# Adjacent token halves in the seven-product projection, bias heads spread over groups, two buffers for the S5 coefficients and another order of S5's first loads

## The chip, the cores and the metric

The kernel runs on one core of a Trainium2 chip. The metric is device microseconds of one execution; lower is better. TensorE (PE) multiplies, VectorE (DVE), ScalarE (ACT) and GpSimd (POOL) do elementwise work, and SyncE (SP) only issues transfers. ACT and POOL issue some transfers too.

## The reference, cut to what matters

The whole reference is two transformer-like blocks of float32 work on 2048 tokens of width 1024. The change touches only the head of the first block:

```python
h = rms_norm(x, norm_gain[l])                    # x: 2048 x 1024
proj = jnp.einsum('bsd,de->bse', h, w_in[l])
q, k, v, z_attn, u_ssm, z_ssm, g = jnp.split(proj, SPLITS, axis=-1)
g_attn, g_ssm = jnp.split(g + b_gate[l], N_BRANCHES, axis=-1)
# ... windowed attention with a bias table: bias = rel_table[t5_bucket(rel)]
y = s5_bidirectional(u_ssm, ...)                 # state space model, 32 groups of 16 channels
# ... sigmoid(g_attn) and sigmoid(g_ssm) gate the two branches
```

The columns `u_ssm` (512) and `g` (2048) of `proj`, 2560 in all, are what the seven-product stage computes. `s5_bidirectional` needs matrices built from its parameters: powers of the complex eigenvalues, input and output matrices, and rotation tables.

## The kernel before, in words

Each engine runs a program written out by hand. Waits are on semaphores; an `at(...)` names the event that has to have come. An engine executes its program strictly in order. SP's program is one queue of transfers, and a wait of SP holds up everything behind it.

**Normalization.** The 16 tiles of x (128 tokens each) are loaded by SP in `sp_norm` in the order of the table `XP`. ACT sums squares (`ac_norm_squares(a, j)`, four tiles for each j), DVE turns sums into factors and scales three of the four tiles of a quarter (`ve_norm_rows`), POOL scales the fourth (`po_norm`, L264), PE transposes (`te_norm`, eight banks for each quarter j of 512 tokens), and ACT and DVE copy the banks to `hT` (`ac_norm_out`, `ve_norm_out`). The quarters are handled in the order 0, 2, 1, 3 (`ORDER4`).

**Seven products.** The 2560 columns go in 20 groups q (`SQ` = 20). Groups 0 to 9 work on token set c = 0 and groups 10 to 19 on c = 1. Each group multiplies a 2 by 2 block matrix of weights (two column blocks of 128, two halves of the 1024 rows) with a 2 by 2 block of tokens (two halves of 512 tokens) by Winograd's form of Strassen's method: seven products P1 to P7 in place of eight. A product is four matmul instructions of 128x512, which the profile shows as eight. `tok(c, half)` says which tokens are the halves: 512c and 1024 + 512c, so set c = 0 is made of quarters 0 and 2. DVE forms the sums of the weights (`ve_st_sums`: S1 to S4, four operations for each group), of the tokens (`ve_st_T1` to `ve_st_T4`, 16 operations for each c) and of the results (u2, u3, c22, c12, c21). ACT copies P1 out (`ac_st_p1`), and writes results: columns of u to the DRAM tensor `ud`, gates through tanh and a scaling to `sgd` (`ac_st_out`, four transfers for each group). It also issues the load of the weights for group q + 2 (`ac_st_load`). Results pass through four SBUF tiles `OUTS`.

PE's order in a group is P1, P5, P6, P7, P2, P3, P4. P3 waits for DVE's c22 of the same group, P2 for ACT's copy of P1, and P7 for c12 of the group before. PSUM banks 0 to 5 go round, 6 and 7 serve side work.

**Side work on DVE.** `ve_side(v, s)` runs at 40 places, s = 2q before c12 of group q and s = 2q + 1 behind c21. Places 2 to 7 hold the scalar parameters of S5 (`ve_prm_angle`, `_coef`, `_powers`, `_turns` with 6 and then 5 rounds). The table `MAT_AT` gives for each of eight quadruples of S5 groups (q4) the place where `ve_mat` starts; it takes three places: step 0 scales the loaded coefficients and makes half of the input matrices, step 1 half of the output matrices, step 2 the other halves. `LAG_AT` is worked out from `MAT_AT` and says behind which group PE, ACT and DVE make the lag blocks. `sp_mat` loads the coefficients `BC` (one buffer, L917) only when the matrices of the quadruple before are stored, and then stores the new ones to `pwd` (L920 to L923). From the event "turns" on POOL builds the rotation tables (`po_rot`).

**Bias.** `te_bias_row` makes one row for each head, `sp_bias` spreads it by a round through DRAM, and `te_bias(t, half)` multiplies four heads with a reversing matrix into banks 6 and 7 in turn. ACT copies each out in `ac_bias`. Half 0 stands behind group 2 and half 1 behind group 3; head h waits for the copy of head h - 2.

**Start of S5.** `sp_ug` (L638) loads the u columns back as `Ug` in 32 transfers, eight for each of four blocks m. Behind it `sp_s5` loads the matrices of S5 groups 0 to 2 (`sp_s5_pw`, L1076), two rotation tables (`sp_s5_rot`, L1082) and lag blocks (`sp_s5_blocks`, L1091). On PE `te_s5_first` (two transposes) waits for the first matrix, a projection tile (L144, 16 matmuls) follows, then `te_s5_states` (L1122) which needs `Ug`; DVE's `ve_s5_states` needs the rotation table.

## Time and profile before

| | us |
|---|---|
| median of 3 runs | 3585.02 |
| lowest and highest | 3581.27 and 3585.95 |
| the profiled execution, its own time | 3582.12 |
| its span, first to last instruction | 3580.4 |
| PE busy | 3385.9 (95%) |
| DVE / POOL / ACT busy | 1815.7 / 1128.6 / 1037.8 |

A row of a timeline merges neighbouring instructions of a line: where it starts, how long from its first start to its last end, the engine, the line and the count, and in brackets how long the engine stood idle before it and what ended that. Only idle time of the engine that bounds a stretch costs anything. Times in the rows are from the span's start.

### The profile page before, as it was taken

How to read it: one execution, taken by the hardware profiler on the slowest of the kernel's cores; microseconds unless marked ns; L12 is line 12 of the kernel's file. 1: busy time of each engine (PE TensorE's matmuls, PEld its weight loads, DVE VectorE, ACT ScalarE, POOL GpSimd, SP SyncE). 2: the span in 40 equal slices, each digit the busy share in tenths (PEclk: the TensorE clock that was granted, in tenths of full speed). 3: DMA queues.
4: the chain of work that ended last, by engine and by line, in shares of the span. 5: the costliest groups of instructions: out<-in, count | busy, mean ns of one | idle time of the engine just before them, and what ended most of it. 6: DMA issues, size and time to landing. Idle time of an engine off the chain costs nothing.

```text
span 3580.4 us, 32518 instructions
## 1 busy us (share of the span) xinstructions
PE 3385.9 (95%) x10992; PEld 1720.9 (48%) x10992; DVE 1815.7 (51%) x4030; ACT 1037.8 (29%) x2567; POOL 1128.6 (32%) x1493
## 2 busy tenths in 40 slices
PE   6899897799999999999999999999999996999998
PEld 3344343455544644444444444555665443444443
DVE  6777664565455475334555556754454554222222
ACT  3222122222210262002234445743332222222222
POOL 1077776730000294000000000765561101334442
PEclk9899999899999999999999999999999998999999
DMA  3234446655445112223231000000102225978885
GB/s 144 97 128 140 151 145 196 170 179 151 136 164 183 65 36 83 82 82 118 73 106 36 24 9 15 1 1 1 71 8 89 101 94 194 351 202 258 260 251 139
DMA packets 146122, 423.61 MB, mean 118 GB/s; under 512 B 37717, under 2 KB 69333, under 8 KB 129790
## 3 DMA queue, kind: packets, MB, share of 16 engines
q1 hardware_dynamic: 85100, 222.22, 18.5%
q0 software_dynamic: 31392, 153.50, 13.8%
q10 hardware_dynamic: 29456, 45.73, 3.8%
q8 instruction: 90, 1.47, 0.2%
q14 instruction: 84, 0.69, 0.1%
HBM read 354.96 MB, written 121.62 MB: 133 GB/s over the span
## 4 chain that ended last, share of the span: by engine, by line
PE 81%; DVE 11%; ACT 3%; DMA 3%; issue 1%; POOL 1%; SPq 0%; ACTq 0%; DVEq 0%; POOLq 0%
PE pst L144 55%; PE pst L376 8%; PE pst L149 6%; DVE arena L166 6%; PE pst L2588 3%; PE pst L2683 3%; PE pst L2591 2%; PE pst L1646 1%; PE pst L1561 1%; DVE arena L169 1%; PE pst L1122 1%; DVE arena L172 1%; ACT arena L155 1%; DMA arena<-rotd 1%; ACT arena L1587 0%
## 5 line engine op out<-in xcount | busy, mean ns | idle before, releaser
L144 PE MATMUL pst<-arena 128*128 128x512 f32 (+5 forms) x5290 | 2141.5, 561 | 34.0 <-ACT arena L154 17.7
L144 PEld LDWEIGHTS pst<-arena 128*128 128x128 f32 (+1 forms) x5290 | 972.0, 191 | 1052.3 <-issue 993.1
L376 PE MATMUL pst<-arena 128*128 128x512 f32 x1120 | 499.0, 605 | 22.5 <-DVE arena L166 21.4
L166 DVE TENSOR_TENSOR arena<-arena 128x512 f32<-128x512 f32 (+9 forms) x903 | 447.0, 496 | 63.7 <-ACT arena L2629 20.1
L166 POOL TENSOR_TENSOR arena<-arena 128x4 f32<-128x4 f32 (+7 forms) x784 | 428.4, 546 | 81.1 <-DVE arena L2392 20.7
L149 PE MATMUL pst<-arena 128*128 128x128 f32 x2080 | 310.8, 281 | 80.5 <-DMA arena<-pwd 30.5
L149 PEld LDWEIGHTS pst<-arena 128*128 128x128 f32 x2080 | 244.6, 143 | 255.6 <-issue 148.1
L376 PEld LDWEIGHTS pst<-arena 128*128 128x128 f32 x1120 | 215.6, 195 | 294.5 <-issue 261.3
L1614 POOL TENSOR_SCALAR arena<-arena 128x384 f32<-128x384 f32 (+1 forms) x128 | 151.5, 1203 | 471.3 <-DVE arena L1606 469.9
L155 ACT ACTIVATE arena<-pst,arena 128x128 f32<-128x128 f32 (+1 forms) x630 | 232.9, 467 | 129.7 <-PE pst L149 127.2
L2572 POOL TENSOR_SCALAR arena<-arena 128x512 f32<-128x512 f32 (+3 forms) x160 | 218.9, 1389 | 146.7 <-DVE arena L166 137.0
L169 DVE TENSOR_SCALAR arena<-arena 128x1 f32<-128x1 f32 (+9 forms) x605 | 164.2, 271 | 125.1 <-ACT arena L2087 39.9
L172 DVE SCALAR_TENSOR_TENSOR arena<-arena 128x512 f32<-128x512 f32 (+4 forms) x441 | 198.6, 450 | 37.0 <-ACT arena L2091 19.4
L175 ACT ACTIVATE arena<-arena 128x1024 f32<-128x1024 f32 x64 | 67.6, 1057 | 502.9 <-DVE arena L1868 350.1
L154 ACT ACTIVATE arena<-pst 128x512 f32<-128x512 f32 (+4 forms) x242 | 121.3, 510 | 313.5 <-PE pst L149 134.8
L172 DVE SCALAR_TENSOR_TENSOR arena<-arena,pst 128x256 f32<-128x256 f32 x96 | 43.3, 451 | 327.0 <-ACT arena L3313 325.3
L166 DVE TENSOR_TENSOR arena<-pst,arena 128x512 f32<-128x512 f32 (+2 forms) x156 | 103.3, 662 | 179.6 <-PE pst L376 106.0
L1993 POOL MEMSET arena<- 128x256 f32 x1 | 0.3, 311 | 476.8 <-ACT arena L155 476.8
L160 DVE COPY arena<-pst 128x512 f32<-128x512 f32 (+2 forms) x202 | 108.7, 545 | 79.1 <-PE pst L149 35.1
L2607 DVE TENSOR_REDUCE arena<-pst 128x2 f32<-128x1024 f32 (+2 forms) x80 | 85.3, 1066 | 114.2 <-PE pst L2591 113.1
L2683 PE MATMUL pst<-arena 128*128 128x256 f32 (+1 forms) x576 | 141.4, 368 | 1.2 <-DVE arena L160 1.2
L2623 ACT ACTIVATE arena<-pst,arena 128x512 f32<-128x512 f32 (+3 forms) x160 | 98.3, 619 | 144.8 <-DVE arena L2607 143.3
(217 smaller groups left out, 2410.4 us busy)
## 6 DMA issues: line engine op xcount, KB each, us to landing
arena<-in_w_ada SPq DMA_DIRECT2D x48, 512.0 KB, 4.6
arena<-in_w_ug ACTq DMA_DIRECT2D x18, 1024.0 KB, 5.8
sgd<-arena ACTq DMA_DIRECT2D x64, 256.0 KB, 2.5
rotd<-arena POOLq DMA_DIRECT2D x32, 512.0 KB, 4.1
arena<-rotd SPq DMA_DIRECT2D x32, 512.0 KB, 4.6
arena<-sgd SPq DMA_DIRECT2D x16, 1024.0 KB, 7.4
arena<-pwd SPq DMA_DIRECT2D x32, 416.0 KB, 5.7
arena<-in_x SPq DMA_DIRECT2D x20, 512.0 KB, 4.4
```

What stands on the lines that cost most here:

```text
L144: x = t.do.matmul(o, l, r, start=(i == 0), stop=(i == len(pairs) - 1))
L149: x = t.do.transpose(o, i, ident[0:i.shape[0], 0:i.shape[0]])
L154: return a.do.activation(o, i, ACT.Copy)
L155: return a.do.activation(o, i, ACT.Identity, bias=0.0 if bias is None else bias, scale=1.0 if scale is None else scale)
L160: return v.do.tensor_copy(o, i)
L166: own(v, s).tensor_tensor(o, a, b, op).then_inc(*inc(s, *event))
L169: own(v, s).tensor_scalar(o, a, s1, s2, o1, o2).then_inc(*inc(s, *event))
L172: own(v, s).scalar_tensor_tensor(out=o, in0=a, scalar=sc, in1=b, op0=o1, op1=o2).then_inc(*inc(s, *event))
L376: x = t.do.matmul(st_bank(q, i), left[:, k, :], right[:, k, :], start=(name in FIRST and k == 0), stop=(k == 3), skip_group_check=name != ...
L1614: p.do.tensor_scalar(P_x, P_x, es[:, c:c + 1], None, MUL).then_inc(*inc("win_po", *(["P", j] if x == 3 else [])))
L2572: p.do.tensor_scalar(P_x, P_x, ff[:, r % 4, x, c:c + 1], None, MUL).then_inc(*inc("mla_po", "P", n, x))
L2683: last_ = t.do.matmul(bank(6 + x)[:, w], V2[:, 2 * hp + x, j, :], PT2[n % 4][:, 256 * l:256 * l + 256][:, w], start=(j == 0), stop=(j == 2 ...
```

## The change

1. **Tokens.** `tok(c, half)` becomes 1024c + 512 half: set 0 is the first 1024 tokens (quarters 0 and 1), set 1 the rest. Only quarters 0 and 1 are needed for groups 0 to 9. Quarter 1 is transposed behind P1 and P2 of group 0 and P1 of group 1; quarters 2 and 3 are transposed two banks at a time in groups 1 and 2, and ACT alone copies them out. POOL scales tiles 7 to 15, nine of them instead of three; DVE makes the factors of tiles 8 to 15 at once (`ve_norm_scales`) behind T3. T4 of set 0 moves ahead of u2 of group 0. The tiles of x have other places in SBUF and are loaded in eight transfers, and the weights of group 1 are loaded ahead of the last three.
2. **Outputs.** The two halves lie side by side, so a group writes two tiles of 1024 (`PAIR`) with two transfers of 512 KB instead of four of 256 KB. For gates ACT issues them (tanh on C11 from PSUM, on the other half from SBUF, one scaling of 1024). The u columns (groups 0, 1, 10, 11) are stored by SP (`sp_st_u`). c22 and c21 of a group now wait for the second tile's store of the group before, c12 and C11 for the first tile's.
3. **Bias.** The eight heads are spread over groups 4 and 5, one behind P6, P7, P3 and P4 each; the row is made behind group 2.
4. **Coefficients.** `BCs` has two buffers; the load for q4 + 2 is issued right behind the stores of q4. `MAT_AT` becomes [8, 12, 15, 20, 23, 27, 30, 33] (before [8, 11, 15, 18, 22, 25, 29, 32]); `LAG_AT` follows as [6, 8, 9, 12, 13, 15, 17, 18] (before [6, 7, 9, 11, 13, 14, 16, 18]).
5. **S5's loads.** SP issues eight loads of `Ug` (m = 0), the matrices of groups 0 to 2, the lag blocks, `Ug` m = 1 and 2, two rotation tables, and last `Ug` m = 3.

```diff
-MAT_AT = [8, 11, 15, 18, 22, 25, 29, 32]
+MAT_AT = [8, 12, 15, 20, 23, 27, 30, 33]
...
-            return slice(1024 * half + 512 * c, 1024 * half + 512 * c + 512)
+            return slice(1024 * c + 512 * half, 1024 * c + 512 * half + 512)
...
             tt(v, "st_ve", u3, st_bank(q, 3), u2, ADD, "u3", q)
-            v.wait_ge(*at("st_pg0", "st", q - 1))
-            tt(v, "st_ve", st_out(q, 0), st_in(q, st_bank(q, 1)), st_in(q, u3), ADD, "c22", q)
+            v.wait_ge(*st_stored(q - 1, 1))
+            tt(v, "st_ve", st_out(q, 1, 1), st_in(q, st_bank(q, 1)), st_in(q, u3), ADD, "c22", q)
...
         def te_st(t):
             te_norm_first(t)
+            te_st_product(t, 0, "P1")
+            te_st_product(t, 0, "P2")
+            te_st_product(t, 1, "P1")
+            te_norm(t, 1, 0, 8)
+            te_st_product(t, 1, "P2")
             for q in range(SQ):
-                te_st_product(t, q, "P1")
-                if q == 0:
-                    te_st_product(t, q, "P2")
-                    te_norm(t, 2, 0, 8)
-                if q == 1:
-                    te_norm(t, 3, 0, 2)
+                if q > 1:
+                    te_st_product(t, q, "P1")
                 te_st_product(t, q, "P5")
-                if q == 1:
-                    te_norm(t, 3, 2, 4)
                 te_st_product(t, q, "P6")
-                if q < 2:
-                    te_norm(t, (1, 3)[q], (0, 4)[q], (2, 6)[q])
+                if q in (1, 2):
+                    te_norm(t, q + 1, 0, 2)
+                if q in (4, 5):
+                    te_bias(t, 4 * q - 16)
                 te_st_product(t, q, "P7")
...
         def sp_mat(s):
+            s.wait_ge(*at("prm_ve", "turns"))
+            sp_mat_load(s, 0)
+            sp_mat_load(s, 1)
             for q4 in range(8):
-                s.wait_ge(*at("prm_ve", "turns"))
-                pw_stored(s, q4 - 1)
-                s.do.dma_start(BC.rearrange("p a b c -> p (a b c)"), T["bc"][q4]).then_inc(*dma("ld_bc", "bc", q4))
...
         def sp_s5(s):
+            sp_ug(s, 0)
             for g in range(3):
                 sp_s5_pw(s, g)
-                if g < 2:
-                    sp_s5_rot(s, g)
             sp_s5_blocks(s, 0)
+            sp_ug(s, 1)
+            sp_ug(s, 2)
+            sp_s5_rot(s, 0)
+            sp_s5_rot(s, 1)
+            sp_ug(s, 3)
```

How the instructions stand at three places. PE at the opening, behind the first 32 transposes, before. L149 are transposes, 128x512 matmuls the products (four for each).

```order
L376 MATMUL pst<-arena 128x512 x8
L149 MATMUL pst<-arena 128x128 x32
L376 MATMUL pst<-arena 128x512 x8
L149 MATMUL pst<-arena 128x128 x8
L376 MATMUL pst<-arena 128x512 x4
```

The same place in the changed kernel:

```order
L382 MATMUL pst<-arena 128x512 x12
L149 MATMUL pst<-arena 128x128 x32
L382 MATMUL pst<-arena 128x512 x32
L149 MATMUL pst<-arena 128x128 x8
L382 MATMUL pst<-arena 128x512 x4
```

Three products stand ahead of the second 32 transposes instead of two, and eight behind them instead of two. On DVE, behind T3 of set 0 (the last four of the x6), before. The 128x4 rows are `rsqrt`, L257 the scaling of three tiles of x, L162 a copy to `hT`.

```order
L166 TENSOR_TENSOR arena<-arena 128x512 x6
L169 TENSOR_SCALAR arena<-arena 128x4 x4
L166 TENSOR_TENSOR arena<-arena 128x4 x2
L172 SCALAR_TENSOR_TENSOR arena<-arena 128x4
...
L257 TENSOR_SCALAR arena<-arena 128x1024 x3
L166 TENSOR_TENSOR arena<-pst,arena 128x512
L162 TENSOR_SCALAR arena<-pst,arena 128x512
L166 TENSOR_TENSOR arena<-pst,arena 128x512 x2
```

And now, where the x4 are T4 of set 0 and the three behind it u2, u3 and c22 of group 0:

```order
L166 TENSOR_TENSOR arena<-arena 128x512 x6
L169 TENSOR_SCALAR arena<-arena 128x8 x4
L166 TENSOR_TENSOR arena<-arena 128x8 x2
L172 SCALAR_TENSOR_TENSOR arena<-arena 128x8
...
L166 TENSOR_TENSOR arena<-arena 128x512 x4
L166 TENSOR_TENSOR arena<-pst,arena 128x512 x2
L166 TENSOR_TENSOR arena<-pst,arena 128x8x64
L166 TENSOR_TENSOR arena<-arena 128x512 x4
```

The scaling of three tiles and the copies to `hT` are gone from this place. PE at the bias (L144, 128x384), before:

```order
L144 MATMUL pst<-arena 8x512
L376 MATMUL pst<-arena 128x512 x28
L144 MATMUL pst<-arena 128x384 x4
L376 MATMUL pst<-arena 128x512 x28
L144 MATMUL pst<-arena 128x384 x4
L376 MATMUL pst<-arena 128x512 x84
```

And now:

```order
L144 MATMUL pst<-arena 8x512
L382 MATMUL pst<-arena 128x512 x40
L144 MATMUL pst<-arena 128x384
L382 MATMUL pst<-arena 128x512 x4
L144 MATMUL pst<-arena 128x384
L382 MATMUL pst<-arena 128x512 x8
```

The two bursts of four heads became single heads with one or more products between them. SP at the start of S5, before:

```order
L930 DMA hkd<-arena 16x4x240 x2
L638 DMA arena<-ud 16x8x256 x32
L1076 DMA arena<-pwd 128x832
L1082 DMA arena<-rotd 128x1024
L1076 DMA arena<-pwd 128x832
L1082 DMA arena<-rotd 128x1024
L1076 DMA arena<-pwd 128x832
L1091 DMA arena<-hkd 16x4x128 x8
L884 DMA zsd<-arena 128x512
```

And now:

```order
L959 DMA hkd<-arena 16x4x240 x2
L658 DMA arena<-ud 16x8x256 x8
L1105 DMA arena<-pwd 128x832 x3
L1120 DMA arena<-hkd 16x4x128 x8
L658 DMA arena<-ud 16x8x256 x16
L1111 DMA arena<-rotd 128x1024 x2
L658 DMA arena<-ud 16x8x256 x8
L904 DMA zsd<-arena 128x512
```

Eight of the 32 loads of `Ug` stand ahead of the first matrix instead of all, and 24 ahead of the first rotation table.

## Rows read from the trace of the kernel before

**Rows 1.** Stretches of the core: busy us of each engine, PEclk, DMA share, GB/s

```profile
178.00:608.50 430.50, 409.84 (x1025) 183.66 (x1023) 289.33 (x415) 92.85 (x145) 329.77 (x620) 0.97 0.44 146
608.50:655.80 47.30, 11.84 (x30) 5.84 (x29) 8.91 (x11) 6.37 (x10) 25.67 (x57) 0.64 0.86 230
```

**Rows 2.** Timeline of PE in the opening

```profile
26.34 3.70 PE L376 MATMUL pst<-arena 128*128 128x512 f32 x8 [0.69 <-ACT arena L154]
30.78 3.69 PE L149 MATMUL pst<-arena 128*128 128x128 f32 x32 [0.74 <-POOL arena L264]
50.13 1.94 PE L149 MATMUL pst<-arena 128*128 128x128 f32 x8 [8.14 <-POOL arena L264]
101.53 1.02 PE L144 MATMUL pst<-arena 33*8 33x512 f32 x2
102.48 24.30 PE L376 MATMUL pst<-arena 128*128 128x512 f32 x56
```

**Rows 3.** Timelines of DVE and POOL in the opening

```profile
39.27 4.39 DVE L166 TENSOR_TENSOR arena<-arena 128x512 f32<-128x512 f32 x6
57.32 1.80 DVE L166 TENSOR_TENSOR arena<-pst,arena 128x512 f32<-128x512 f32 x2 [4.46 <-PE pst L376]
26.87 3.77 POOL L264 TENSOR_SCALAR arena<-arena 128x1024 f32<-128x1024 f32 x1 [24.97 <-DVE arena L172]
```

**Rows 4.** Timeline of PE at the bias

```profile
126.61 1.45 PE L144 MATMUL pst<-arena 128*128 128x384 f32 x4
132.27 2.92 PE L144 MATMUL pst<-arena 128*128 128x384 f32 x4 [4.20 <-ACT arena L154]
134.99 25.42 PE L376 MATMUL pst<-arena 128*128 128x512 f32 x56
175.25 2.93 PE L144 MATMUL pst<-arena 128*128 128x384 f32 x4 [13.54 <-ACT arena L154]
```

**Rows 5.** Timeline of DVE in groups 3 and 4

```profile
151.74 2.87 DVE L166 TENSOR_TENSOR arena<-arena 128x512 f32<-128x512 f32 x4
188.69 0.69 DVE L166 TENSOR_TENSOR arena<-pst,arena 128x512 f32<-128x512 f32 x1 [5.90 <-PE pst L376]
199.06 10.43 DVE L166 TENSOR_TENSOR arena<-arena 128x128 f32<-128x128 f32 x9
```

**Rows 6.** Timelines of PE and DVE: the waits of groups 6, 10 and 13

```profile
250.99 10.06 PE L376 MATMUL pst<-arena 128*128 128x512 f32 x16 [7.41 <-DVE arena L166]
363.10 32.66 PE L376 MATMUL pst<-arena 128*128 128x512 f32 x72 [6.54 <-DVE arena L166]
445.38 10.14 PE L376 MATMUL pst<-arena 128*128 128x512 f32 x16 [6.38 <-DVE arena L166]
...
481.54 1.92 PE L940 MATMUL pst<-arena 128*16 128x128 f32 x16
...
240.81 2.62 DVE L169 TENSOR_SCALAR arena<-arena 128x128 f32<-128x128 f32 x3 [10.51 <-DMA arena<-in_bc]
437.96 0.87 DVE L169 TENSOR_SCALAR arena<-arena 128x128 f32<-128x128 f32 x3 [12.02 <-DMA arena<-in_bc]
```

**Rows 7.** Timelines of SP, PE and DVE at the start of S5

```profile
601.50 26.06 SPq L638 DMA_DIRECT2D arena<-ud  x32
637.93 0.69 PE L149 MATMUL pst<-arena 128*128 128x128 f32 x2 [29.43 <-DMA arena<-pwd]
...
650.13 0.68 DVE L1140 TENSOR_TENSOR arena<-pst,arena 128x512 f32<-128x512 f32 x1
...
655.78 4.32 PE L144 MATMUL pst<-arena 128*128 128x256 f32 x10 [4.54 <-DVE arena L1155]
```

**Rows 8.** Transfers issued from 600 to 640 us: count, size, median us to landing

```profile
arena<-rotd SPq DMA_DIRECT2D x2, 512.0 KB, 11.9
```

**Rows 9.** The page's transfers: stores of 512 KB

```profile
rotd<-arena POOLq DMA_DIRECT2D x32, 512.0 KB, 4.1
```

**Rows 10.** Tile `sgd`: landing of its 64 stores of 256 KB

```profile
DMA to landing us min/median/max: 2.0/2.5/9.5
```

More of the change, by code:

```diff
@@ L307, in build, with p1 @@
         TS = [reg(64 + 8 * i, 4, 512) for i in range(4)]
-        OUTS = [reg(96 + 2 * i, 512) for i in range(4)]
-        p1, u2, u3 = reg(104, 512), reg(106, 512), reg(108, 512)
+        PAIR = [reg(96 + 4 * i, 1024) for i in range(2)]
+        u2, u3 = reg(106, 512), reg(108, 512)
+        def p1(q):
+            return reg(205 if q == 1 else 104, 512)
         FIRST = {"P1": 0, "P5": 1, "P6": 2, "P7": 3}
@@ new lines, in ac_st_p1, with ac_st_C11 @@
+            if q > 1:
+                a.wait_ge(*at("st_ve", "u2", q - 1))
+            acopy(a, p1(q), st_bank(q, 0)).then_inc(*inc("st_ac", "p1", q))
+        def ac_st_C11(a, q):
+            a.wait_ge(*at("st_pe", "P2", q))
+            a.wait_ge(*st_stored(q - 1, 0))
+            o, i = st_out(q, 0, 0), 2 * (q % SP_) - UT
+            if i < 0:
+                acopy(a, o, st_in(q, st_bank(q, 0))).then_inc(*inc("st_ac", "C11", q))
+                return
+            a.wait_ge(*at("prm_ve", "bgc"))
+            a.do.activation(o, st_bank(q, 0), ACT.Tanh, scale=0.5, bias=bgc[:, i:i + 1]).then_inc(*inc("st_ac", "C11", q))
@@ new lines, in ac_st_gate @@
+        def ac_st_gate(a, q, i):
+            gi, c = 2 * (q % SP_) + i - UT, q // SP_
+            if gi < 0:
+                return
+            o = PAIR[i]
+            if i == 0:
+                a.wait_ge(*at("st_ve", "c12", q))
+            else:
+                a.wait_ge(*at("st_ve", "c22", q))
+                a.wait_ge(*at("st_ve", "c21", q))
+            a.wait_ge(*at("prm_ve", "bgc"))
+            x = o if i else st_out(q, 0, 1)
+            own(a, "st_ac").activation(x, x, ACT.Tanh, scale=0.5, bias=bgc[:, gi:gi + 1]).then_inc(*inc("st_ac"))
+            own(a, "st_ac").activation(o, o, ACT.Copy, scale=0.5, bias=0.5).then_inc(*inc("st_ac", "half", q, i))
+            a.wait_ge(*at("st_ac", "half", q, i))
+            a.do.dma_start(sgd[gi][:, c * 1024:(c + 1) * 1024], o).then_inc(*dma(f"st_pg{i}", "st", q))
@@ L476, in ac_st_load, with sp_st_u @@
+        def sp_st_u(s, q, i):
+            n, c = 2 * (q % SP_) + i, q // SP_
+            if i == 0:
+                s.wait_ge(*at("st_ac", "C11", q))
+                s.wait_ge(*at("st_ve", "c12", q))
+            else:
+                s.wait_ge(*at("st_ve", "c21", q))
+            s.do.dma_start(ud[n * 128:n * 128 + 128, :, c * 128:c * 128 + 128],
+                           PAIR[i].rearrange("p (t n) -> p t n", t=8)).then_inc(*dma(f"st_ud{i}", "st", q))
         def ac_st_load(a, q):
@@ L655, in sp_bias @@
             s.do.dma_start(nsk, T["sink"]).then_inc(*dma("ld_par", "nsk"))
+            for q in range(2):
+                for i in range(2):
+                    sp_st_u(s, q, i)
             s.wait_ge(*at("side_ac", "brow"))
@@ L672, in te_bias_row, with te_bias @@
             mm(t, bank(6)[0:8, :], [(tab[0:33, :], oh[0:33, :])]).then_inc(*inc("side_pe", "brow"))
-        def te_bias(t, half):
+        def te_bias(t, h):
             t.wait_ge(*at("ld_bias", "biasR"))
             t.wait_ge(*at("bias_po", "rid"))
-            for h in range(4 * half, 4 * half + 4):
-                t.wait_ge(*(at("side_ac", "bias", h - 2) if h >= 2 else hT_evac(3, 7)))
-                mm(t, bank(6 + h % 2)[:, 0:384], [(rid, biasR[:, h, :])]).then_inc(*inc("side_pe", "bias", h))
+            t.wait_ge(*(at("side_ac", "bias", h - 2) if h > 1 else hT_evac(3, 7)))
+            mm(t, bank(6 + h % 2)[:, 0:384], [(rid, biasR[:, h, :])]).then_inc(*inc("side_pe", "bias", h))
         def ac_bias_row(a):
@@ L966, in ve_mat @@
             c8_ = slice(8 * q4, 8 * q4 + 8)
-            B1, B2, C1, C2 = (BC[:, k, :, :] for k in range(4))
+            B1, B2, C1, C2 = (BCs[q4 % 2][:, k, :, :] for k in range(4))
             CAs, b1, b2, x2 = CA2[q4 % 2], b1s[q4 % 2], Bb[:, 0, :, :], Bb[:, 1, :, :]
@@ L978, in ve_mat @@
                 v.wait_ge(*at("side_pe", "H", q4 - 2))
-                if q4 == 1:
-                    v.wait_ge(*at("side_pe", "bias", 7))
                 tt(v, q, b1, B1, cr, MUL)
@@ L989, in ve_mat @@
             if step == 1:
+                if q4 == 1:
+                    v.wait_ge(*at("side_pe", "bias", 7))
                 ve_mat_outputs(v, q4, 0)
@@ L1186, in sp_s5_channels @@
             s.wait_ge(*at("s5_pe", "y", 8 * m - 1))
-            for j in range(4):
-                s.wait_ge(*at(f"st_pg{j}", "st", SQ - 1))
+            for i in range(2):
+                s.wait_ge(*st_stored(SQ - 1, i))
             s.do.dma_start(yT[m][p:p + 16], ytd[g].rearrange("(t c) n -> c t n", t=8)).then_inc(*dma("ld_yT", "yT", g))
```

255 lines of the change are left out of this document (117 added, 138 removed).

## The prediction

> **What bounds the kernel now.** I read the stretches first. From 178.0 to 608.5 us the core is in groups 4 to 19 of the seven-product stage: PE is busy for 409.8 of 430.5 us, DVE for 289.3. From 608.5 to 655.8 PE works for 11.8 of 47.3 us while the transfer engines are 0.86 busy [rows 1]. So PE sets the pace, and what can be won are its gaps and the slow clock behind them. The timelines of PE show four kinds. In the opening it waits 8.14 us for POOL's scaled tile [rows 2]; at the bias it waits 4.20 and 13.54 us for ACT's copies [rows 4]; in groups 6, 10 and 13 it waits 7.41, 6.54 and 6.38 us for DVE [rows 6]; at the start of S5 it waits 29.43 us for the first matrix [rows 7]. A full group at the high clock takes 24.15 us (56 matmuls of 0.431; the row's 24.30 counts one more tail), a product 3.44, eight transposed banks 3.69 [rows 2]. I call the end of the last product E; before, E is 608.5.
>
> **Opening, to the end of group 2 (before: 126.6).** P2 of group 0 ends at 30.0 as before. P1 of group 1 follows (33.5) and hides POOL's tile, which is ready at 26.87 + 3.77 = 30.6 [rows 3]. Eight banks with 0.6 for the copies that free them: 37.8. P2 of group 1: 41.2. P5, P6, P7 of group 0: 51.5. P3 needs c22 of group 0, and DVE is late: T3 ended at 43.7 before [rows 3] and now does about 2 later, because the quarter is transposed 2 to 3 us later. Then come `rsqrt` (2.6: from the x6 row's end, 43.7, to POOL's start, 50.13 - 0.1 - 3.77), T4 (4 x 0.73), u2 (0.7), u3 and c22 (1.80, rows 3): 54.1. That is a wait of 2.6. Four products (P3, P4, P5, P6) with no wait: 67.9. POOL's tiles 8 to 11 start at about 48.8 and take 4 x 3.77 = 15.1: ready at 63.9, 4 us ahead of need; tiles 12 to 15 are ready at 79, well ahead of group 2. P7, P3, P4 and eight banks, with 1.1 for c22 (four banks stood there before, now two): 82.9. Group 2 is 24.15 + 3.7 for the last eight banks + 1.0 for the bias row [rows 2] + 0.5 for ACT's last copy: 112.2. **Gain 14.4**, ends 10 (if the 2.6 brings the low clock) and 16 (no waits).
>
> **Bias and groups 3 to 5 (before: 126.6 to 226.3, three groups later).** Removed: 4.20 + 13.54 of waits, 1.45 + 2.92 twice for the matmuls, 1.1 of slow clock in the group behind (25.42 against 24.30) [rows 4]: 27.6, or 27.3 from start to start. Added: eight heads at 0.36 = 2.9. But the 13.54 covered something. DVE finishes c22 of group 3 at 151.7 and works without a pause on sums, `turns` 6 rounds, c12, c21, `turns` 5 rounds until 188.69 - 5.90 = 182.8 [rows 5]: 31.1 us for one group, where PE needs 24.2. Without the burst DVE is late by: c22 of group 4 is ready 15.6 + 31.1 + 2.2 = 48.9 behind the start of group 3; PE could begin P3 of group 4 at 24.15 + 17.2 + 0.7 for two heads + 1.1 (ACT's copy of P1 queued behind the gates of group 3, which wait for the late c12 and c21) = 43.2. **A new wait of 5.7 us at P3 of group 4**, and 3 for the clock: the 7.41 is followed by 16 matmuls in 10.06 for 6.9 [rows 6]. The slow step 0 of group 4 (9 operations in 10.43 with POOL at work, rows 5) then fits: c12 of group 4 is due 10.6 into group 5 and comes 6 into it. Gain 27.3 - 2.9 - 1.1 - 5.7 - 3.0 = **14.6**, ends 10 and 22. End of group 5: 112.2 + 72.4 + 12.7 = 197.3.
>
> **Groups 6 to 19 (before: 226.3 to 608.5 = 382.2).** Fourteen groups are 338.1, eight lag blocks of 1.85 (the row of 1.92 less its tail, rows 6) are 14.8: 352.9. The rest, 29.3, is 20.6 of waits and 8.1 of slow clock behind them and rounding. Two of the three waits follow a wait of DVE for the coefficients (10.51 and 12.02, rows 6), which SP fetched only when the matrices before were stored; with two buffers that load is issued a quadruple ahead. What stays is the wait for the stores themselves, some 7 us from QA; where steps are adjacent (places 14/15, 22/23, 32/33) c12, c21 and nine operations cover about 5 of it. The third wait stands in group 10, behind group 9 with T1 to T4 and two matrix steps; the new table has none in group 9. The adjacent places give DVE about 19 us of side work where 17.5 fit, so I leave 1.3 for each of three: 4. **Gain 25.3**, ends 10 (POOL doubling a step at all three, 10.43 for some 5) and 29. E = 197.3 + 352.9 + 4 = 554.2. Two larger stores instead of four cost ACT nothing: two tanh and two scalings fewer, each of twice the length.
>
> A group's c22 now waits for the second tile's store of the group before. From c21: 1.1 tanh, 1.1 scaling, about 4.1 for 512 KB [rows 9] and 0.2 = 6.5; between c21 and c22 PE leaves 14.5. Free unless DVE is over 8 late.
>
> **Start of S5 (before: E to E + 47.3).** SP's 32 loads take from 601.5 to 627.6 [rows 7], and the matrix lands 10 us later (637.9). Now eight go ahead; the matrix is issued near E - 2.5 and lands near E + 3. Transposes, tile and states take PE until E + 16. But DVE then needs the rotation table, and 24 `Ug` loads and three matrices stand ahead of it: 3.15 + 1.28 + 0.26 MB, where before it was 4.19 + 0.43. The same bytes, with the engines full. Before, the table was issued at 628.2 and landed 11.9 later [rows 8], E + 31.6. I take E + 30 now, as 1 KB pieces are fewer. DVE needs 5.65 from there to the first gates (650.13 to 655.78, rows 7), so PE runs steadily from E + 35.6. **Gain 11.7**, ends 2 (table no earlier than DVE wanted it before) and 26 (table at E + 15).
> The Trainium skill ("DMA: Bandwidth & Descriptors", section "Issuing engines are not separate DMA queues") says that all transfers run on the same 16 engines and interleave, whoever issues them. By that rule the new order of loads moves no byte earlier in total, only the matrix before the rest; the row of a 0.86 busy stretch agrees.
>
> **Sum.** 14.4 + 14.6 + 25.3 + 11.7 = 66.0. The profiled execution took 3582.1: 3516.1. The median of the runs is 2.9 above it: **3519**. What lies behind S5 is PE at work and needs nothing that the shift could miss: POOL's rotation tables start 24 us earlier (turns) and run ahead of S5.
>
> **Rivals.**
> *A. Nothing uncovered, tables early.* DVE's side work of group 3 fits (it would have to be 6 us shorter) or the table lands by E + 20. Against it: 31.1 us of unbroken work, and equal bytes. 8.7 or 10 more: 3510, with both 3500.
> *B. The start of S5 stays.* PE waits for the table instead of the matrix and E + 47 stands. For it: equal bytes and full engines; against: the chain matrix, tile, table was serial and is now side by side. 3531.
> *C. DVE short in the middle.* POOL's operations stretch DVE's (10.43 for nine, rows 5), and every adjacent pair stalls PE for 5 and 3 of clock: 24 - 4 = 20 lost: 3539.
> The Trainium skill ("Trainium Architecture — The Big Picture", section "What this means for kernel authors") calls the port that DVE and GpSimd share an exclusive lock, not a split. The row of 10.43 agrees that DVE slows; no row says how often it will hit the steps where they now stand.
> *D. Slower.* The new loop c21, gate, store, c22 closes over 24 us: 2.2 + store + 0.9 + sums 2.9 + side work 6 + c12 and c21 1.4 = 13.4 + store. It decides from a store of 10.8 us; to lose all 66 over 17 groups it must be 3.9 longer, 14.7; at 16 it gives 3519 + 17 x 5.2 = 3607. Against: landings of 256 KB are 2.0 to 9.5 with a median of 2.5 [rows 10].
> *E. No net change.* The gain is given back behind S5, where a load or POOL's work would have to be tied to an absolute time: 3585.
>
> **How the numbers follow.** The forecast has 0.52, A 0.13, B 0.14, C 0.15, D 0.03, E 0.03. The range holds the forecast with A, B and most of C: 3498 to 3542. A difference below 0.2% (7 us) can't be told from none: faster 0.94, same 0.03, slower 0.03.
>
> **What would show it.** PE's timeline: group 2 ending near 112; one wait for DVE of 5 to 7 us at P3 of group 4 and none for ACT at the bias; no `in_bc` among what DVE waits for; E near 554; the first wait at S5 under 6 us and then one for the rotation table of 10 to 20 ahead of the first output; groups of S5 steady from about 590. Wrong would be: group 3 or 4 without a wait, waits of PE for stores (c22 late), more than 10 us of waits in groups 6 to 19, or a span behind S5 that differs by over 3 us.

## The result, and the profile after

| | before | after |
|---|---|---|
| median, us | 3584.75 (4 runs) | 3545.14 (4 runs) |
| lowest and highest | 3581.27 and 3585.95 | 3537.49 and 3549.83 |
| profiled execution, own time | 3582.12 | 3544.84 |
| its span | 3580.4 | 3543.1 |
| E, the end of the last product | 608.5 | 580.1 |
| first output of S5 | 655.78 | 615.98 |

The ratio is 0.9889, with a 95% interval of 0.987 to 0.9908: faster by 1.1%, 39.6 us. The forecast was 3519, so 26 of 66 us did not come, and the time lies 3 us above the range (3498 to 3542).

The gaps of PE in the changed kernel, opening to group 5 (to be laid beside [rows 2, 4]):

```profile
52.86 17.06 PE L382 MATMUL pst<-arena 128*128 128x512 f32 x32 [2.82 <-DVE arena L166]
...
76.19 3.70 PE L382 MATMUL pst<-arena 128*128 128x512 f32 x8 [1.09 <-DVE arena L166]
...
113.94 1.01 PE L144 MATMUL pst<-arena 33*8 33x512 f32 x2 [1.33 <-ACT arena L155]
114.88 11.43 PE L382 MATMUL pst<-arena 128*128 128x512 f32 x26
...
155.37 3.70 PE L382 MATMUL pst<-arena 128*128 128x512 f32 x8 [1.16 <-ACT arena L154]
163.80 5.91 PE L382 MATMUL pst<-arena 128*128 128x512 f32 x8 [4.73 <-DVE arena L166]
...
200.88 9.61 PE L382 MATMUL pst<-arena 128*128 128x512 f32 x22
```

The bracket is the idle time ahead of the row and what ended it. Up to 200.9 they stand where they were forecast: c22 of group 0, c22 of group 1, ACT's last copy, and P2 and P3 of group 4. The 8.14, 4.20 and 13.54 of before are gone. From group 6 to the start of S5:

```profile
269.62 7.13 PE L382 MATMUL pst<-arena 128*128 128x512 f32 x16 [1.29 <-DVE arena L166]
...
313.46 3.57 PE L969 MATMUL pst<-arena 128*16 128x128 f32 x16 [10.63 <-DVE arena L166]
...
508.27 5.40 PE L382 MATMUL pst<-arena 128*128 128x512 f32 x8 [1.96 <-ACT arena L154]
518.40 9.53 PE L382 MATMUL pst<-arena 128*128 128x512 f32 x16 [4.73 <-DVE arena L166]
...
583.70 0.44 PE L149 MATMUL pst<-arena 128*128 128x128 f32 x2 [3.60 <-DMA arena<-pwd]
...
615.98 3.81 PE L144 MATMUL pst<-arena 128*128 128x256 f32 x10 [19.58 <-DVE arena L1184]
```

The three waits for DVE of [rows 6] are gone too, but there are four others. L969 is the lag block (L940 before). A product of 128x512 x8 takes 3.70 at the high clock; the one that starts at 508.27 took 5.40, at a granted clock of 0.68. The stretches of the core, columns as in [rows 1]; the first row is the four products behind the wait of 2.82:

```profile
52.86:69.76 16.90, 16.90 (x33) 7.25 (x33) 7.60 (x8) 0.00 (x0) 16.90 (x6) 0.82 0.42 123
178.00:580.10 402.10, 383.48 (x968) 172.54 (x966) 271.70 (x371) 78.05 (x100) 302.77 (x569) 0.97 0.45 152
580.10:616.00 35.90, 11.24 (x29) 5.49 (x29) 8.23 (x11) 7.21 (x10) 20.61 (x41) 0.71 1.08 275
```

The gain by part, from the same milestones as the forecast:

| part | forecast | measured |
|---|---|---|
| opening, to the end of group 2 (126.6; now 114.9) | 14.4 | 11.7 |
| bias and groups 3 to 5 (99.7; now 86.0) | 14.6 | 13.7 |
| groups 6 to 19 (382.2; now 379.2) | 25.3 | 3.0 |
| start of S5 (E + 47.3; now E + 35.9) | 11.7 | 11.4 |
| behind the first output of S5 (2924.6; now 2927.1) | 0 | -2.5 |
| sum | 66.0 | 37.3 |

Every part but one came within 3 us of its forecast. Groups 6 to 19 missed theirs by 22.3. Fourteen groups and eight lag blocks are 352.9 without a wait; the measured 379.2 is that, plus 18.6 of waits (1.29 + 10.63 + 1.96 + 4.73), plus 7.7 of slow clock by difference.

**The wait of 10.63.** The third lag block (`te_lag(2)`, behind group 9 in both kernels) needs the sum of the second (`side_ve`, "H", 1), and `ve_lag(1)` stands at place 2 x `LAG_AT`[1] + 2. The new table moves it from place 16 to 18. DVE there, in the changed kernel:

```profile
292.57 1.49 DVE L166 TENSOR_TENSOR arena<-pst,arena 128x512 f32<-128x512 f32 x2 [2.63 <-PE pst L382]
294.16 18.60 DVE L166 TENSOR_TENSOR arena<-arena 128x512 f32<-128x512 f32 x17
312.86 0.21 DVE L166 TENSOR_TENSOR arena<-arena,pst 16x64 f32<-16x64 f32 x1
313.10 0.21 DVE L166 TENSOR_TENSOR arena<-arena 16x64 f32<-16x64 f32 x1
```

The 17 are T1 to T3 of set 1 (12), then the four weight sums of group 10, and the first small operation of the lag; the two 16x64 operations shown end it, and 0.15 later PE goes on. PE waits for 0.4 us of work that is queued behind 18.6.

**The waits of 1.96 and 4.73, at P2 and P3 of group 17.** (The expectations below call it group 16; the lag blocks of the trace count it as 17.) Places 32 and 33, before c12 and behind c21 of group 16, are adjacent:

```profile
488.77 12.04 DVE L166 TENSOR_TENSOR arena<-arena 16x64 f32<-16x64 f32 x10
500.73 1.48 DVE L166 TENSOR_TENSOR arena<-pst,arena 128x512 f32<-128x512 f32 x2
502.12 0.86 DVE L169 TENSOR_SCALAR arena<-arena 128x128 f32<-128x128 f32 x3
503.09 1.92 DVE L166 TENSOR_TENSOR arena<-arena 128x128 f32<-128x128 f32 x6
513.85 2.30 DVE L166 TENSOR_TENSOR arena<-arena 128x512 f32<-128x512 f32 x3 [8.85 <-DMA pwd<-arena]
```

The first row is the end of a lag sum and the nine matrix operations of place 32 (the row names only its first form). The second is c12 and c21 of group 16, held up by place 32 until the matrices were finished at 500.7. POOL was busy for 11.5 of the 12.7 us up to then, mostly on 128x512; experiment 2 shows what that cost. ACT's gates, and its copy of P1 of group 17 behind them, wait for these: 1.96 at P2. Then place 33 waits 8.85 for the store of the matrices, which landed 13.1 after they were finished, and c22 of group 17 stands behind: 4.73 at P3. The transfer engines were full in that stretch (a share of 1.01 from 508.3 to 513.7). Whether that made the store late was not tried.

### The profile page after: what moved, and what is told of

It is laid out like the page before. It is cut to its first block, busy times and chain, and to the rows that moved or that the text cites. A ratio compares the mean times of both kernels' runs of the same rounds, so it can differ in the third digit from the quotient of the medians.

```text
span 3543.1 us, 32439 instructions
## 1 busy us (share of the span) xinstructions
PE 3380.4 (95%) x10992; PEld 1717.4 (48%) x10992; DVE 1811.2 (51%) x4003; ACT 1029.2 (29%) x2527; POOL 1147.4 (32%) x1499
## 3 DMA queue, kind: packets, MB, share of 16 engines
q0 software_dynamic: 31392, 153.50, 13.9%
## 4 chain that ended last, share of the span: by engine, by line
PE 82%; DVE 9%; ACT 3%; DMA 2%; issue 1%; POOL 1%; SPq 1%; DVEq 0%; ACTq 0%; POOLq 0%
PE pst L144 54%; PE pst L382 10%; PE pst L149 5%; DVE arena L166 4%; PE pst L2619 3%; PE pst L2714 3%; PE pst L2622 2%; PE pst L1679 1%; DMA arena<-rotd 1%; PE pst L1594 1%; POOL arena L1647 1%; ACT arena L155 1%; DVE arena L169 1%; PE pst L1151 1%; DVE arena L172 1%
## 5 line engine op out<-in xcount | busy, mean ns | idle before, releaser
L144 PE MATMUL pst<-arena 128*128 128x512 f32 (+5 forms) x5290 | 2137.8, 560 | 33.9 <-DVE arena L1184 22.5
L144 PEld LDWEIGHTS pst<-arena 128*128 128x128 f32 (+1 forms) x5290 | 970.3, 191 | 1051.1 <-issue 1010.4
L382 PE MATMUL pst<-arena 128*128 128x512 f32 x1120 | 498.1, 604 | 18.6 <-DVE arena L166 14.7
L166 DVE TENSOR_TENSOR arena<-arena 128x512 f32<-128x512 f32 (+8 forms) x897 | 450.0, 503 | 73.1 <-ACT arena L2660 19.6
L149 PE MATMUL pst<-arena 128*128 128x128 f32 x2080 | 308.8, 280 | 42.5 <-DVE arena L256 15.1
L149 PEld LDWEIGHTS pst<-arena 128*128 128x128 f32 x2080 | 242.9, 142 | 217.4 <-issue 148.5
L155 ACT ACTIVATE arena<-pst,arena 128x128 f32<-128x128 f32 (+1 forms) x638 | 236.7, 468 | 138.3 <-PE pst L149 135.2
L169 DVE TENSOR_SCALAR arena<-arena 128x1 f32<-128x1 f32 (+10 forms) x601 | 164.4, 274 | 95.1 <-ACT arena L2118 39.9
```

The lines of the kernel that those rows point to most:

```text
L144: x = t.do.matmul(o, l, r, start=(i == 0), stop=(i == len(pairs) - 1))
L149: x = t.do.transpose(o, i, ident[0:i.shape[0], 0:i.shape[0]])
L155: return a.do.activation(o, i, ACT.Identity, bias=0.0 if bias is None else bias, scale=1.0 if scale is None else scale)
L166: own(v, s).tensor_tensor(o, a, b, op).then_inc(*inc(s, *event))
L169: own(v, s).tensor_scalar(o, a, s1, s2, o1, o2).then_inc(*inc(s, *event))
L382: x = t.do.matmul(st_bank(q, i), left[:, k, :], right[:, k, :], start=(name in FIRST and k == 0), stop=(k == 3), skip_group_check=name != ...
```

## The experiments

Each edit is made to the changed kernel, unless the text says otherwise. E stands with each time, since it is where the stage ends and is read from the same place of every trace (the start of the first row of S5 less the wait ahead of it). The kernel before took 3599.15 beside experiments 1 to 4 (one run, 12 to 14 above its medians elsewhere), 3585.16 beside 5 to 7 (one run) and 3587.35 (median of 9) beside 8 to 11. So times are compared within one of these sets, and across them only E. Experiments 8 and 9 are timed in five rounds, the others are single runs.

E has a scatter of its own: in the eight kernels that keep the change's places for the scalar work (the changed one and experiments 1 to 5, 9 and 10), group 6 begins between 200.2 and 202.9. From there to E it took, in us:

| kernel | group 6 to E |
|---|---|
| the changed kernel | 379.2 |
| 1, the lag later | 368.6 |
| 2, POOL late | 362.9 |
| 3, two buffers | 370.1 |
| 4, S5's loads only | 376.2 |
| 5 and 9, the old table | 359.7 and 359.5 |
| 8, old table, two buffers, other spread | 362.8 |
| 10, new table with 1 and 3 | 365.3 |
| 11, other spread alone | 376.5 |

Experiment 4 runs the changed kernel's program unaltered in this stretch. It has the wait of 10.63 again, behind 18.60 of DVE, and 1.92 and 4.10 in group 17. So the two waits are no accident of one profile, and differences below 3 us in this table say nothing.

**1. The third lag block one group later.**

```diff
         LAG_AT = [(m + 2) // 2 + 1 for m in MAT_AT]
+        LAG_AT[2] = 10
```

> The third lag block moves from behind group 9 to behind group 10; nothing else changes. Theory 'order': PE waited 10.63 us there because the block needs the second block's sum, which DVE makes only in group 9 behind the token sums T1 to T3. Then the wait goes, nothing replaces it (DVE idled 10.7 us right behind it), and E, the end of the last product (580.1 in the changed kernel), comes 10 to 13 us earlier; some of it could come back as a different wait in group 16. Rival 'DVE short': DVE's late c12 of group 9 holds P7 of group 10 instead, and E moves less than 4 us.

Measured: 3534.34, E 569.4, 10.7 earlier. PE's gaps:

```profile
309.67 23.47 PE L382 MATMUL pst<-arena 128*128 128x512 f32 x48 [4.11 <-DVE arena L166]
500.78 3.70 PE L382 MATMUL pst<-arena 128*128 128x512 f32 x8 [1.52 <-ACT arena L154]
508.42 8.83 PE L382 MATMUL pst<-arena 128*128 128x512 f32 x16 [3.94 <-DVE arena L166]
```

The wait ahead of the lag block is gone. Since DVE is as late as before, a wait of 4.11 takes its place at P5 of group 10, whose weight sum S1 stands behind T1 to T3 in the same block. So the lag's place was the dearest victim of the late DVE, not the only one, and the expectation that nothing would replace the wait was wrong. Of the 10.7 us, 6.5 are the wait that went less the wait that came; the rest is less slow clock behind it and smaller waits in groups 8 and 17.

**2. POOL's rotation tables begin only behind T3 of set 1.**

```diff
             p.wait_ge(*at("prm_ve", "turns"))
+            p.wait_ge(*at("st_ve", "T3", 1, 3))
```

> POOL begins the rotation tables only when T3 of set 1 is done (about 306 us instead of 161). Read only up to 320 us; later parts shift. Theory 'port': the 17 DVE operations ahead of c12 of group 9 took 18.60 us because POOL's long operations stood beside them. Without POOL they take 11.7 to 12.6, as the 16 in the kernel before (11.66), the wait of PE before the third lag block falls from 10.63 to 4 to 5, and matrix steps in groups 5 to 8 keep 4 to 5 us each. Rival: the operations are slow for another reason (transfers, PE reading); they stay at 17 or more.

Measured: 3536.28, E 565.7. The same 17 operations of DVE took 12.27 us, with POOL busy for 2.53 of these, and the wait at the lag block is 4.31:

```profile
307.56 3.36 PE L969 MATMUL pst<-arena 128*16 128x128 f32 x16 [4.31 <-DVE arena L166]
```

So of the 10.63 about 6.3 were DVE's slowness beside POOL, and 4.3 are left for the place of the lag's sum. What POOL does in that stretch decides, as the view by form of the block shows for the changed kernel (DVE first, then POOL; busy us and mean ns behind the bar):

```profile
L166 DVE TENSOR_TENSOR arena<-arena 128x512 f32<-128x512 f32 x16 | 17.4, 1088 | 1.2
...
L166 POOL TENSOR_TENSOR arena<-arena 128x512 f32<-128x512 f32 x6 | 8.7, 1442 | 0.5
L166 POOL TENSOR_TENSOR arena<-arena 128x256 f32<-128x256 f32 x6 | 5.9, 979 | 0.5
```

And for the same work in the kernel before (from 329.03, 16 of them in 11.66):

```profile
L166 DVE TENSOR_TENSOR arena<-arena 128x512 f32<-128x512 f32 x16 | 11.1, 692 | 0.6
...
L166 POOL TENSOR_TENSOR arena<-arena 128x16 f32<-128x16 f32 x6 | 3.9, 650 | 0.5
L166 POOL TENSOR_TENSOR arena<-arena 128x8 f32<-128x8 f32 x6 | 3.5, 578 | 0.5
L166 POOL TENSOR_TENSOR arena<-arena 128x32 f32<-128x32 f32 x5 | 3.3, 665 | 0.4
```

The stretches of the two blocks, first the kernel before, then the changed one:

```profile
329.03:340.69 11.66, 11.66 (x40) 5.66 (x39) 11.08 (x17) 2.67 (x4) 10.40 (x17) 1.00 0.61 209
```

```profile
294.16:312.76 18.60, 8.67 (x21) 3.54 (x19) 17.52 (x17) 0.69 (x1) 16.93 (x16) 0.88 0.21 77
```

POOL was busy for 10.40 of 11.66 and 16.93 of 18.60 us. Beside its narrow operations DVE's mean is 692 ns, no more than with POOL all but idle (12.27 for 17); beside 128x256 and 128x512 it is 1088. The transfer engines were busier in the quick block (0.61) than in the slow one (0.21), so they do not explain it. A table is built in widening steps from 128x4 to 128x512, so it is the phase of POOL's cycle at the block that matters. Behind 307 this kernel also moves the later phases, so its E does not price the first block alone. Place 32 shows a second one. The same ten operations that took 12.04 in the changed kernel took 7.02 here, the wait of 1.96 is gone, and 2.68 is left of the 4.73:

```profile
485.59 7.02 DVE L166 TENSOR_TENSOR arena<-arena 16x64 f32<-16x64 f32 x10
```

**3. Two buffers for the output matrices.** The wait for the last quadruple's store moves from step 0 to step 1.

```diff
-        BAs = reg(175.5, 4, 256)
+        BA2 = [reg(175.5, 4, 256), reg(110, 4, 256)]
...
-                pw_stored(v, q4 - 1)
+                if q4 == 1:
+                    v.wait_ge(*at("side_pe", "bias", 7))
+                pw_stored(v, q4 - 2)
                 ve_mat_inputs(v, q4, 0)
             if step == 1:
-                if q4 == 1:
-                    v.wait_ge(*at("side_pe", "bias", 7))
+                pw_stored(v, q4 - 1)
                 ve_mat_outputs(v, q4, 0)
```

The second buffer lies where bias data lay, so the wait for the last bias head moves from step 1 to step 0 of the second quadruple.

> The input matrices get a second buffer, so step 0 of a quadruple no longer waits for the stores of the quadruple before; step 1 does. Theory 'stores': the 8.85 us that DVE waited for pwd in group 16 go, and with them PE's 1.96 and 4.73 there and the slow clock behind them; E comes 8 to 11 us earlier. Rival 'DVE short': with 12.04 us for nine operations and the lag in the same group DVE is late anyway, and E moves less than 4.

Measured: 3528.43, E 570.3, 9.8 earlier:

```profile
311.32 3.20 PE L969 MATMUL pst<-arena 128*16 128x128 f32 x16 [10.48 <-DVE arena L166]
505.16 12.36 PE L382 MATMUL pst<-arena 128*128 128x512 f32 x24 [2.34 <-ACT arena L154]
```

DVE's wait for the store is gone, of PE's 6.69 in group 17 2.34 are left, and the 1.29 at 269.62 does not stand there either. What is left is a wait for ACT, whose gates still wait for the c12 that place 32 holds up (12.03 for its ten operations here). The other cause is untouched.

**4. Both rotation tables ahead of `Ug` 1 to 3.**

```diff
             sp_s5_blocks(s, 0)
-            sp_ug(s, 1)
-            sp_ug(s, 2)
             sp_s5_rot(s, 0)
             sp_s5_rot(s, 1)
+            sp_ug(s, 1)
+            sp_ug(s, 2)
```

> The two rotation tables are issued behind the lag blocks and ahead of Ug m = 1, 2 and 3, about 15 us earlier. Theory 'queue': the 19.58 us that PE waits ahead of S5's first output are the bytes of 16 Ug loads ahead of the table in SP's queue; the table lands 10 to 16 us earlier and the wait falls to 4 to 9. Rival 'engines full': the table shares the engines with the 2 MB of projection weights and the stores, and the wait falls by less than 5 us.

Measured: 3542.31, E 578.0. The first output of S5 comes at E + 25.5 instead of E + 35.9, but the fourth matrix is late:

```profile
603.51 4.61 PE L144 MATMUL pst<-arena 128*128 128x256 f32 x10 [6.12 <-DVE arena L1184]
624.69 0.69 PE L149 MATMUL pst<-arena 128*128 128x128 f32 x2 [5.62 <-DMA arena<-pwd]
```

SP in the same kernel:

```profile
582.04 28.25 SPq L658 DMA_DIRECT2D arena<-ud  x24
...
615.02 0.37 SPq L1111 DMA_DIRECT2D arena<-rotd  x1
```

The third rotation table and the fourth matrix are issued only behind 24 loads that take 28.25 us to issue. From E to the end it is 2962.6, against 2963.0 in the changed kernel, so no gain is seen behind the first output. One profile each can't exclude one: experiments 5 and 9 show two profiles of one kernel 7 us apart there.

**5. The old table in the changed kernel.**

```diff
-MAT_AT = [8, 12, 15, 20, 23, 27, 30, 33]
+MAT_AT = [8, 11, 15, 18, 22, 25, 29, 32]
```

> The changed kernel with the old table of places [8, 11, 15, 18, 22, 25, 29, 32] (lag blocks behind 6, 7, 9, 11, 13, 14, 16, 18); all else as changed. Theory 'table': the 10.63 us at the third lag block belong to the new table; they go (the second block's sum is made in group 8), and waits for stores come in group 5 or 6 and 13; E between 565 and 580. Rival: the loss in groups 6 to 19 comes from the pair stores or the faster pace itself, and a wait of the same 10 us appears elsewhere in groups 9 to 11 with E at 580 or later.

Measured: 3524.76, E 561.0, 19.1 earlier. All waits of PE in groups 6 to 19:

```profile
314.33 3.70 PE L382 MATMUL pst<-arena 128*128 128x512 f32 x8 [0.39 <-DVE arena L166]
321.24 29.43 PE L382 MATMUL pst<-arena 128*128 128x512 f32 x64 [3.21 <-ACT arena L154]
351.31 7.13 PE L382 MATMUL pst<-arena 128*128 128x512 f32 x16 [0.63 <-DVE arena L166]
```

E came out below the 565 that was expected at the least, and the waits for stores that were expected in groups 5, 6 and 13 are not there. It is 4.2 us of waits instead of 18.6, and only the second row shows a slow clock behind its wait (64 matmuls at 0.431 are 27.6). The same edit, timed in five rounds (experiment 9), confirms it. The new table of places, the one part of the change with no other work in it, cost about 20 us.

**6. S5's scalar work spread evenly, from place 3 on.**

```diff
-            if s == 4:
+            if s == 3:
                 ve_prm_coef(v)
-            if s == 5:
+            if s == 4:
                 ve_prm_powers(v)
+            if s == 5:
+                ve_prm_turns(v, 0, 4)
             if s == 6:
-                ve_prm_turns(v, 0, 6)
+                ve_prm_turns(v, 4, 8)
             if s == 7:
-                ve_prm_turns(v, 6, 11)
+                ve_prm_turns(v, 8, 11)
```

> DVE's parameter work moves up: coefficients to place 3, powers to place 4, the eleven rounds of turns in three pieces at places 5, 6 and 7. Theory 'uncovered': the new waits of PE in group 4 (1.16 for ACT, 4.73 for DVE, slow clock behind) exist because places 6 and 7 hold 27 us; they go, and the end of group 5 (200.9) comes 7 to 9 us earlier. Rival: the work is only moved, DVE is late in group 3 instead, and the end of group 5 moves less than 3.

Measured: 3545.82, E 578.8. Group 6 begins at 203.4, 2.5 later than in the changed kernel, so the rival held. The two waits of group 4 are gone, and a greater one stands ahead of the bias row:

```profile
121.86 1.86 PE L144 MATMUL pst<-arena 33*8 33x512 f32 x2 [10.15 <-ACT arena L155]
```

ACT in that kernel tells why (L155 copies the transposed tokens, L488 is the tanh of a gate that needs c12):

```profile
118.80 0.72 ACT L488 ACTIVATE arena<-arena 128x512 f32<-128x512 f32 x1 [10.54 <-DVE arena L166]
...
121.03 1.26 ACT L155 ACTIVATE arena<-pst,arena 128x512 f32<-128x512 f32 x2 [0.42 <-ACT arena L489]
```

The last two copies of quarter 3 stand behind the gate of group 2 on ACT, the gate waits for c12, and c12 now stands behind the powers (50 small operations) at place 4.

**7. The kernel before with the new order of S5's loads alone.** `sp_ug` is split by m as in the change and the calls follow its order.

> The kernel before with only the new order of S5's loads. The sum gave this part 11.7 us. Expected: E unchanged within 3 us, PE's 29.43 us wait for the matrix falls to 3 to 5, a wait of 16 to 22 for the rotation table takes its place, and PE runs steadily 10 to 13 us earlier relative to E (47.3 before). Rival 'nothing': steady work begins at E + 45 or later.

Measured: 3575.28, E 610.1, against 3585.16 of the kernel before beside it. The first matrix is waited for 3.81 instead of 29.43, and the first output comes at E + 34.0 instead of E + 47.3:

```profile
613.94 0.44 PE L149 MATMUL pst<-arena 128*128 128x128 f32 x2 [3.81 <-DMA arena<-pwd]
```

The term of 11.7 is shown alone: 13.3 at the first output, against 10 to 13 expected. From E to the end of the span it is 8.4 (2963.5 against 2971.9), with the same scatter of some 7 us upon it.

**8. The version that the causes point to:** the old table, two buffers for the output matrices (experiment 3), and the scalar work so that place 4 stays light.

```diff
-            if s == 4:
+            if s == 3:
                 ve_prm_coef(v)
+            if s == 4:
+                ve_prm_turns(v, 0, 2)
             if s == 5:
                 ve_prm_powers(v)
             if s == 6:
-                ve_prm_turns(v, 0, 6)
+                ve_prm_turns(v, 2, 7)
             if s == 7:
-                ve_prm_turns(v, 6, 11)
+                ve_prm_turns(v, 7, 11)
```

> The changed kernel with the old MAT_AT, two buffers BAs for the output matrices, and S5's scalar work spread otherwise: coef at place 3, two rounds of turns at place 4, powers at place 5, five rounds at 6 and four at 7. With the old table alone the last product ended at 561.0 and the time was 3524.8; what PE still waited for was 1.15 for ACT and 4.72 for DVE in group 4, with 2.5 of slow clock behind them. Theory (a round of turns is 2.5 us on DVE, so groups 3 and 4 carry 5 us less): both waits go, group 5 ends near 193 instead of 200.9, the last product near 553, time 3517, ratio to the kernel before 0.981. Rival (DVE's work is only shifted ahead, and ACT's copies of the last token quarters stand behind it as they did with powers at place 4): a wait for ACT of over 3 us before the bias row, time 3525 or more.

Measured: 3516.95, median of five (3515.83 to 3520.85); the ratio to the kernel before is 0.9806, 95% interval 0.9793 to 0.9819. That beats both kernels and fits the expectation. Groups 3 to 5 have one wait of 0.67:

```profile
157.15 3.70 PE L382 MATMUL pst<-arena 128*128 128x512 f32 x8 [0.67 <-DVE arena L166]
...
192.03 8.32 PE L382 MATMUL pst<-arena 128*128 128x512 f32 x19
```

Group 6 begins at 192.0 (200.9 in the changed kernel), and E is 554.8. From group 6 to E it is no shorter than the old table alone, with 7.0 us of waits instead of 4.2. So what it gained over experiment 9 stands ahead of group 6, and no gain from the second buffer is seen once the old table is in; no run has that buffer and the old table alone. DVE waits there 3.71 for a store of `ud` ahead of c22 of group 11, and PE 2.13 for that c22. The stretch behind, columns as in [rows 1], has a granted clock of 1.00:

```profile
195.00:554.80 359.80, 352.78 (x906) 158.84 (x904) 255.36 (x350) 74.48 (x94) 280.94 (x509) 1.00 0.46 161
```

**9. The old table alone, in rounds.**

> The changed kernel with the old MAT_AT and nothing else, timed in rounds. Theory (the new table is what lost the gain of groups 6 to 19; the single look gave 3524.8): 3521 to 3529, a ratio to the kernel before of 0.983 and 20 us below the changed kernel's median of 3545.1. Rival (the single look was a lucky phase of POOL's table cycle): the median comes out at 3535 or above.

Measured: 3526.33, median of five (3521.67 to 3533.03), ratio 0.9826, 95% interval 0.9813 to 0.984. Its interval does not touch that of the changed kernel (0.987 to 0.9908). E is 562.0 in this profile and 561.0 in experiment 5. The spans of the two profiles are 3531.3 and 3523.0, so the same kernel differs by 7 us behind E.

**10. The new table with both repairs:** experiments 1 and 3 together.

> The changed kernel with its new MAT_AT, the third lag sum moved to group 10, and two buffers BAs. Alone the first edit ended the stage 10.7 us sooner and the second 9.8. Theory (two separate causes, in groups 9 and 16, make up the loss): the last product ends near 580.1 - 10.7 - 9.8 = 559.6, time near 3518 to 3524, and PE waits less than 8 us in all in groups 6 to 19. Rival (each edit only moves DVE's lateness, as the new wait of 4.11 in group 10 of the first run hints): the last product ends at 565 to 570 and waits of 4 us or more stand in other groups.

Measured: 3529.9, E 567.7. That is 12.4 earlier than the changed kernel and not 20.5: the rival. Group 6 began 1.5 later in this profile; from there to E the two edits gained 13.9, where alone they gained 10.6 and 9.1. Of that shortfall of 5.8 up to 3 can be scatter; the rows show the rest: PE waits 8.7 in all here, against 18.6 in the changed kernel, 10.3 with the first edit and 13.2 with the second. PE's gaps, and DVE in group 17:

```profile
312.25 23.16 PE L382 MATMUL pst<-arena 128*128 128x512 f32 x48 [4.31 <-DVE arena L166]
503.04 3.70 PE L382 MATMUL pst<-arena 128*128 128x512 f32 x8 [1.51 <-ACT arena L154]
508.18 7.13 PE L382 MATMUL pst<-arena 128*128 128x512 f32 x16 [1.44 <-DVE arena L166]
...
507.43 0.69 DVE L166 TENSOR_TENSOR arena<-pst,arena 128x512 f32<-128x512 f32 x1 [2.87 <-DMA sgd<-arena]
```

The causes are not independent. DVE is late in group 9 wherever the lag stands, and PE meets it at the next thing it needs. Its load alone does not decide: with the old table DVE has two matrix steps more in group 9, and PE waits 4.2 in all. There the second block's sum is made a group earlier, and the token and weight sums took 15.66 for 16 beside another phase of POOL. In group 17 DVE, freed of one store, waits 2.87 for that of the gates. With the new table the repairs give back 12.4, where the old table gives back 19.1 with none.

**11. The scalar work of experiment 8 alone.**

> The changed kernel with the scalar work spread as coef 3, two rounds of turns 4, powers 5, five rounds 6, four rounds 7, and nothing else. Theory: the waits of 1.16 and 4.73 in group 4 go without the wait of 10.15 for ACT that powers at place 4 brought; group 5 ends near 193; the rest as it was, last product near 572, time near 3537. Rival (place 4 may hold no more than coef did, 5.5 us of rounds are as bad): a wait for ACT ahead of the bias row of more than 3 us, time 3542 or above.

Measured: 3533.93, E 569.1, 11.0 earlier (572 was expected). Group 6 begins at 192.6, so 8.3 of it is made in groups 3 to 5 as expected, and the wait ahead of the bias row is 0.61. The rest, 2.7, stands in the middle and is within the scatter; the block of DVE took 17.64 there instead of 18.60 and the lag block waited 9.67 instead of 10.63.

## Why the prediction was partly wrong

**Opening, 14.4 against 11.7.** Right in its waits. The wait at P3 of group 0 is 2.82 for 2.6, P1 of group 1 hides POOL's tile, and PE does not wait for a tile of POOL again. What the sum put at nothing, and named only as its low end, is the slow clock behind the 2.82: the four products took 16.9 for 13.8, at a granted clock of 0.82. P3 had begun 1.2 before the forecast (52.9 for 54.1): P2 of group 0 began 1.6 earlier than in the kernel before, which was not forecast and whose cause was not sought. So part of the nearness is luck. The bias row waited 1.33 for 0.5.

**Bias and groups 3 to 5, 14.6 against 13.7.** The new wait at P3 of group 4 was forecast at 5.7 with 1.1 for ACT's copy ahead of it; the rows have 4.73 and 1.16. P3 began 48.9 behind the start of group 3, as worked out for c22. The heads were mis-sized: the row of 1.45 holds four matmuls, and a head is two, so a head costs PE 0.65 (149.32 to 149.97) and not 0.36, 5.2 in all for 2.9. The smaller waits, and 2.5 of slow clock for 3.0, hid that, so the sum was near by luck. Experiment 11 shows the cause of the wait: 5 us less of `turns` in the two places and both waits fall to 0.66 in all.

**Groups 6 to 19, 25.3 against 3.0.** This is the step that failed, and in it two sentences. "The new table has none in group 9" looked at the matrix steps. It passed over `ve_lag(1)`, which the same table moves into group 9 behind T1 to T3, while its customer on PE did not move: 10.63 and its slow clock, where the sum had nothing. "I leave 1.3 for each of three: 4" took some 7 us from QA to the store's landing; it was 13.1 at places 32 and 33, and cost 6.69 with place 32 ahead of it, and its slow clock. In all the waits were 18.6 and the slow clock 7.7, where the sum had 4. At the other two adjacent pairs PE waited 1.29 (P3 of group 8, behind place 15) and nothing, as allowed for. With the old table the stage took 359.7 from group 6 to E (experiment 5), near the 356.9 that was forecast for the new one. (The split of 29.3 into 20.6 and 8.1 leaves 0.6 over; no later term uses it.) That the coefficients' second buffer removes the waits of [rows 6] was right, with either table.

Rival C named DVE beside POOL as a loss, and gave it 20 us at three adjacent pairs, 5 of wait and 3 of clock each. One pair of the three behaved so: at 32/33 POOL added 5.0 to place 32 (experiment 2), and PE lost 6.69 and its slow clock. The other place where POOL cost time, the block of group 9 at 6.3, C did not name, nor the lag's sum. That its 20 is near the 22.3 is luck.

**Start of S5, 11.7 against 11.4.** The first matrix landed at E + 3.6 for E + 3, the first output came at E + 35.9 for E + 35.6, with the wait for the rotation table (19.58) between, inside the forecast 10 to 20. Experiment 7 shows the gain alone. Experiment 4 brings the first output 10 earlier and shows no gain behind it. Rival B is refuted. So is A: the wait of 4.73 came, and the table landed at E + 31.

**Behind S5, 0 against -2.5.** Two profiles of one kernel differ there by 8 us (experiments 5 and 9), so no cause can be read from it, and rival E is refuted.

**Rival D**, the loop through the larger stores, did not decide. The transfers of `sgd` (32 stores and 16 later reads) landed in 2.6 to 10.9 us, 4.7 at the median, against the 10.8 from which it bites. In the changed kernel DVE waits for none of them up to E. Single waits of this kind came in other runs: 2.96 in experiment 3, 1.81 and 2.87 in experiment 10, and 2.2 to 3.7 for a store of `ud` with the old table.

**Sum.** 28.7 us are missing from the sum (66.0 against 37.3), 22.3 of them in the failed term. With that one alone wrong the time would have been 3541.3, just inside the range; the 6.4 of small misses in the other terms carried it out; 2.6 came back because the median lies 0.3 above the profiled execution and not 2.9. The range took C's loss with every other term at its forecast and left no room for both.
